# Near-bias loads placed behind key block 2, and the second sample softmax done in three parts, in a hybrid decoder layer

**Profile.** The page is one execution under the profiler, slowest core; times in us unless marked ns, Lnnn a source line. Parts: engine busy times, 40 slices in busy tenths (PEclk is TensorE's granted clock), DMA queues, the critical chain, the costliest instruction groups (busy, mean ns, idle before and its releaser), DMA issues.

```text
span 1371.0 us, 17800 instructions
## 1 busy us (share of the span) xinstructions
PE 1225.5 (89%) x6825; PEld 692.9 (51%) x6825; DVE 384.1 (28%) x764; ACT 235.7 (17%) x514; POOL 189.4 (14%) x282
## 2 busy tenths in 40 slices
PE   4999959899999999999999997998887888877976
PEld 2344434375767676788888555343333333322432
DVE  3479866521323233200000225311111001010104
ACT  3121234322323232100000122000000000000002
POOL 2323423200101011100000001101011000010000
PEclk9999989999999999999999998899999999999998
DMA  9969998972645542552104626899999999999975
GB/s 352 363 220 319 321 388 315 372 312 62 245 159 175 126 120 55 158 146 77 62 0 160 254 31 182 327 404 423 424 423 422 427 425 424 424 422 424 424 306 199
DMA packets 116152, 372.59 MB, mean 272 GB/s; under 512 B 10948, under 2 KB 56533, under 8 KB 96622
## 3 DMA queue, kind: packets, MB, share of 16 engines
q1 hardware_dynamic: 93664, 308.96, 58.7%
q0 software_dynamic: 19280, 55.49, 11.9%
q10 hardware_dynamic: 3134, 7.16, 1.7%
HBM read 359.29 MB, written 22.36 MB: 278 GB/s over the span
## 4 chain that ended last, share of the span: by engine, by line
PE 65%; DMA 25%; DVE 4%; SPq 3%; ACT 2%; issue 2%; POOL 0%; ACTq 0%; POOLq 0%; DVEq 0%
PE ps L1675 62%; DMA ring<-in_w_exp_up 20%; PE ps L1686 2%; DMA ring<-in_cache_k 2%; DMA ring<-in_cache_v 1%; SPq L450 1%; SPq L452 1%; DMA work<-in_x_prompt 1%; DVE work L1370 1%; DMA h_rows<-ring 1%; DVE work L1664 0%; SPq L476 0%; DVE work L1669 0%; DVE ring L1158 0%; ACT hx L698 0%
## 5 line engine op out<-in xcount | busy, mean ns | idle before, releaser
L1675 PE MATMUL ps<-ring,work 128*64 128x512 f32 (+3 forms) x1952 | 448.5, 597 | 70.1 <-DMA ring<-in_w_exp_up 48.2
L1675 PEld LDWEIGHTS ps<-ring,work 128*64 128x64 f32 (+2 forms) x1952 | 159.9, 144 | 323.4 <-issue 269.8
L1675 PE MATMUL ps<-ring,hx 128*32 128x256 f32 (+3 forms) x1584 | 275.4, 449 | 16.6 <-DVE ring L1158 7.3
L1675 PEld LDWEIGHTS ps<-ring,hx 128*32 128x32 f32 (+1 forms) x1584 | 158.9, 147 | 115.5 <-issue 79.1
L1675 PE MATMUL ps<-hx,ring 128*128 128x272 f32 x768 | 180.7, 395 | 0.6 <-DVE work L1370 0.6
L1675 PEld LDWEIGHTS ps<-hx,ring 128*128 128x128 f32 x768 | 146.3, 191 | 31.8 <-DVE work L1370 1.1
L1675 PE MATMUL ps<-work,ring 128*128 128x272 f32 (+2 forms) x464 | 97.7, 369 | 0.7 <-ACT ring L990 0.7
L1629 DVE TENSOR_TENSOR work<-work,ps 128x256 f32<-128x256 f32 x32 | 13.5, 421 | 280.4 <-ACT work L1028 280.4
L1675 PEld LDWEIGHTS ps<-work,ring 128*128 128x128 f32 (+1 forms) x464 | 81.4, 188 | 18.6 <-issue 2.7
L1686 PE MATMUL ps<-cst,work 128*128 128x128 f32 (+4 forms) x349 | 65.6, 306 | 27.4 <-DMA work<-in_norm_g 7.7
L1028 ACT ACTIVATE work<-ps 128x256 f32<-128x256 f32 x32 | 12.3, 384 | 434.7 <-PE ps L1675 434.7
(11 more groups left out here) (306 smaller groups left out, 761.4 us busy)
## 6 DMA issues: line engine op xcount, KB each, us to landing
ring<-in_w_exp_down SPq DMA_DIRECT2D x32, 2048.0 KB, 22.6
ring<-in_w_exp_gate SPq DMA_DIRECT2D x31, 2048.0 KB, 17.8
ring<-in_w_exp_up SPq DMA_DIRECT2D x31, 2048.0 KB, 22.2
ring<-in_w_ada SPq DMA_DIRECT2D x12, 2048.0 KB, 23.0
ring<-in_cache_k SPq DMA_DIRECT2D x64, 256.0 KB, 9.5
ring<-in_cache_k POOLq DMA_DIRECT2D x64, 256.0 KB, 6.5
ring<-in_cache_v SPq DMA_DIRECT2D x64, 256.0 KB, 11.1
ring<-in_cache_v POOLq DMA_DIRECT2D x64, 256.0 KB, 6.5
```

The costliest lines, as they stand in the source:

```text
L1675: return pe.matmul(out, lhsT, rhs, start=start, stop=stop, **k)
```

**Starting point.**

| | before |
|---|---|
| median of 3 runs | 1369.53 us (1369.01 to 1375.62) |
| profiled execution, its own time | 1372.72 us |
| span of the profile | 1371.0 us |
| TensorE matmul busy | 1225.5 us, 89% |
| VectorE busy | 384.1 us, 28% |
| ScalarE busy | 235.7 us, 17% |
| GpSimd busy | 189.4 us, 14% |
| moved by DMA, mean over the span | 372.59 MB, 272 GB/s |

**Reference program.**

```python
def moba_sequence(q, k, v, rel_bias, offset):      # for the prompt offset 0, for a sample 2048
    ...
    gate = jnp.einsum('hqd,hnd->hqn', q_c, k_mean)                 # k_mean: mean of each block of 256 keys
    _, sel = lax.top_k(jnp.where(is_past, gate, -jnp.inf), n_sel)  # 3 blocks for each query and head
    ...
    logit_sel = jnp.einsum('hqd,hqnkd->hqnk', q_c, k_sel) * scale + bias_sel
    ...
    logit_own = jnp.einsum('hqd,hkd->hqk', q_c, k_own) * scale + rb_t[:, t5_bucket(dist_own)]
    ...
    p = jax.nn.softmax(logits, axis=-1)
    ...
    out = jnp.einsum('hqnk,hqnkd->hqd', p_sel, v_sel) + jnp.einsum('hqk,hkd->hqd', p_own, v_own)

def one(a):                                        # for each of the 8 sample sequences
    qb, kn, vn, pages = a
    k_past = cache_k[layer, pages].reshape(past_len, A_HEADS, A_HEAD_DIM)
    v_past = cache_v[layer, pages].reshape(past_len, A_HEADS, A_HEAD_DIM)
    ...
    return moba_sequence(qb, k_full, v_full, rel_bias, past_len)
```

**Modification.** It has two parts. In GpSimd's order of issue all eight near-bias loads stand behind the odd pages of key block 2, instead of one behind each of the key blocks 8 to 15. The softmax of the second half of the samples, which VectorE did in steps 0 (ranking of blocks, biases, maximum) and 1 (normalisation), is spread: ranking in step 0, biases at the end of step 1, maximum at the end of step 2, normalisation at the end of step 3. ScalarE's exponent of that half moves from step 0 to step 3, and the turning of its weights begins at step 4 instead of 2. Its wait on the freed bank is written for the new steps; a wait of ScalarE on its own earlier copy goes.

```diff
-        TURN_AT, SELECT_AT = 2, 10
+        TURN_AT, SELECT_AT = 4, 10
...
             for i in range(KEY_BLOCKS):
                 half_pages("k", i)
-                if i >= 8:
-                    a = i - 8
+                for a in range(P // COPIES if i == 2 else 0):
                     src = bass.AP(tensor=bias_dram.tensor, offset=P - 1 - COPIES * a, ap=[[TAB - 1, COPIES], [COPIES * TAB, AH], [1, 2 * P]])
                     pool.dma_start(near[COPIES * a:COPIES * a + COPIES], src).then_inc(s("near_in"), 16)
...
-                if z == 0:
-                    act.wait_ge(*after("cT_kept"))
+                if z == 3:
                     exponent(1)
...
-            def softmax_max(g):
-                logit = logits[g]
+            gate, comb = st[:, 80:88], st[:, 88:96]
+
+            def blocks_ranked(g):
                 dve.wait_ge(s("sc_taken"), 4 * g + 4)
...
+            def biases_added(g):
+                logit = logits[g]
                 near_part = logit[:, PAST - PAGE:PAST]
...
-                dve.tensor_reduce(st[:, 48:49], logit, AX.X, ALU.max, negate=True).then_inc(s("l_max"), 1)
+
+            def row_max(g):
+                dve.tensor_reduce(st[:, 48:49], logits[g], AX.X, ALU.max, negate=True).then_inc(s("l_max"), 1)
...
                 if n == 9:
-                    softmax_max(0)
+                    blocks_ranked(0)
+                    biases_added(0)
+                    row_max(0)
...
                 if z == 0:
-                    softmax_max(1)
-                if z == 1:
-                    softmax_norm(1)
+                    blocks_ranked(1)
                 if 1 <= z <= UNITS:
...
+                if z == 1:
+                    biases_added(1)
+                if z == 2:
+                    row_max(1)
+                if z == 3:
+                    softmax_norm(1)
...
             def later_weights_turned(q):
                 pe.wait_ge(s("l_norm"), 2)
                 pe.wait_ge(s("pr_T"), 5 + q)
-                if q >= 2:
-                    pe.wait_ge(s("p_ov"), q - 1)
+                pe.wait_ge(s("p_ov"), q + TURN_AT - 3)
```

More of the change, by code:

```diff
@@ L1194, in own_logits @@
                 last.then_inc(*done("own_taken"))
-            def softmax_max(g):
-                logit = logits[g]
+            gate, comb = st[:, 80:88], st[:, 88:96]
+            def blocks_ranked(g):
                 dve.wait_ge(s("sc_taken"), 4 * g + 4)
-                gate, comb = st[:, 80:88], st[:, 88:96]
-                link(dve.tensor_reduce(gate, grid(logit[:, 0:PAST], NBLK), AX.X, ALU.add))
+                link(dve.tensor_reduce(gate, grid(logits[g][:, 0:PAST], NBLK), AX.X, ALU.add))
                 c0, c1 = grid(cmp8[:, 0, 0:64], 8), grid(cmp8[:, 1, 0:64], 8)
```

**Effect.** The kernel now needs 0.64% less time.

| | before | after |
|---|---|---|
| median | 1373.54 us (1369.01 to 1375.62, 6 runs) | 1363.28 us (1359.42 to 1365.35, 6 runs) |
| profiled execution, its own time | 1372.72 us | 1363.37 us |
| span of the profile | 1371.0 us | 1361.7 us |

The ratio is 0.9936, with a 95% interval of 0.9916 to 0.9956: 8.8 us less by the ratio (6.0 to 11.5 us). The runs of before are its first three and three more.

What follows compares the result with a forecast made beforehand. The prediction took transfers and TensorE to bound the page stage in turn. It summed 5 us at the last key block and 4 us of later value waits to 9 us, giving 1360.5 us, between 1354 and 1368.

Steps and rivals of the forecast that it cites:

- Near-bias loads cost about 10 us of transfers: Page stage, 114 to 161 us: full DMA engines move 324 instead of 390 GB/s, some 10 us if near loads alone cause it.
- The moved loads fall into a stretch whose end is nearly free of transfers: Behind key block 2, the near loads fall into the stretch to 80 us, so the last key block lands sooner.
- 5 us at the last key block: End of the keys: VectorE's 3.23 us wait and about as long for two blocks ahead, counted as 5 us, bounded by TensorE's work.
- TensorE's wait for the normalised weights moves, to some 7 us at step 4: Value stream: the 6.02 us wait goes, but later weights make TensorE wait some 7 us at step 4, returning most of it.
- Two value blocks free their slots sooner, worth about 4 us of later waits: Value stream: earlier slots remove the 263 GB/s gap over 20 us and later waits for values, about 4 us in sum.

**Why the prediction was right.**

The kernel took 8.8 us less (6.0 to 11.5 us). The main cause: the stretch from the first key blocks to the end of the attention is 6.7 us shorter in the profiles (207.7 instead of 214.4 us), and nothing behind it takes that back (1091.4 instead of 1092.1 us to the end of the span). Another 1.85 us between the two profiles lie ahead of this stretch, and their cause is not shown. Two causes of similar size make up the gain: the late key blocks are no longer held up by slow bias loads (with only these moved the kernel took 3.0 us less), and the value stream no longer pauses for the softmax (with only that changed it took 3.3 us less).

- *Near-bias loads cost about 10 us of transfers.* The prediction took that from the lower rate during the keys, and it held. Issued into a nearly idle stretch the loads kept all DMA engines full for some 9 us, for 1.05 MB. With the load order alone changed, the stretch of the later key blocks is 8.6 us shorter (104.15 to 95.56 us), and VectorE no longer waits for the last blocks. The rate there rose from 324 to 346 GB/s and not to 390; the engines were no longer always full (share 0.97), and whether anything else holds the rate down is not shown.
- *The moved loads fall into a stretch whose end is nearly free of transfers.* This was the weak step: the prediction put no cost on the new place. The stretch to 80 us is free at its end, from about 69 us in the kernel before, but the loads are issued at 59 to 63 us, where pages of key blocks 1 and 2 are still on their way. At the lower rate those pages land late: VectorE waited 5.16 us for block 1, and the stretch of the first key blocks grew from 20.45 to 25.94 us. With the loads held back until two key blocks were transposed it was 20.45 us again, and the time 11.6 us below the kernel before instead of 8.8 us, though the intervals of the two overlap a little.
- *5 us at the last key block.* The size was about right by luck: the stretch of the later blocks gained 8.6 us, more than the 5 us, and 4.1 to 5.5 us, put at nothing, were paid at the first blocks. With the load order alone changed, the kernel took 0.9978 of the time before (0.9965 to 0.9992), 3.0 us less.
- *TensorE's wait for the normalised weights moves, to some 7 us at step 4.* It was 7.73 us there, against 6.02 us before. VectorE finished the last other work of step 3 ahead of time and then idled 2.74 us for ScalarE's exponent. TensorE idled through the wait; its granted clock averaged 0.62 of full speed from 200 to 210 us, between its levels of 1.2 and 2.4 GHz, and the values behind the wait took 3.33 us instead of the 1.92 us of the same matmuls elsewhere. That cost is not new: behind the wait of the kernel before they took 3.35 us.
- *Two value blocks free their slots sooner, worth about 4 us of later waits.* Value blocks 1 and 2 were used before the wait instead of behind it, the rate from 200 to 220 us rose from 263 to 351 GB/s, and the 5.3 us of waits for values at the end of the attention vanished. With the softmax alone changed, the stretch from the last key fold to the end of the attention is 3.8 us shorter and the kernel took 0.9976 of the time before (0.9963 to 0.9988), 3.3 us less. A longer wait on TensorE was worth it, because it no longer stopped the transfers: from 200 to 210 us they ran at 386 GB/s instead of 276.

5 + 4 = 9 us was forecast and 8.8 us measured (6.0 to 11.5 us). So close a match is partly luck: in the 5 us a larger gain and an unforeseen cost nearly cancel, and the two parts measured alone give 3.0 and 3.3 us. The 2.5 us between their sum and 8.8 us are within the intervals, and no run accounts for them.

**What to carry to other kernels.**

A wait on the busiest engine is best judged by what it starves: here TensorE's wait for the softmax weights grew from 6.02 to 7.73 us and the kernel became 3.3 us faster by that part alone, since two transfer slots came free ahead of it. Before a small load is moved "into a gap", compare the moment of its issue with what is in flight then, not with the middle of the gap: between 59 and 63 us the bias loads met pages that were needed next; some 14 us later they met nearly idle engines, and the kernel took 11.6 us less than before instead of 8.8 us. A load's price is the time for which it fills the DMA engines, and the rate of a stretch at full share shows it, not its bytes.

**What the runs showed of the hardware.**

Loads to 16 neighbouring partitions filled all DMA engines (share 1.0) at a low rate: eight of them, 1.05 MB, took some 9 to 10 us when almost alone, about 105 to 117 GB/s, while key pages to 128 partitions ran at 389 GB/s right behind them. Together with pages the full engines moved 172 GB/s from 64 to 68 us; with the same bytes written to 16 partitions eight apart they moved 248 GB/s in the same 4 us. The Trainium skill, SBUF — State Buffer, section "Door 1: The DMA port swizzle", says that the rate depends on how many of 16 ports the partitions reach, and gives 104 GB/s for partitions 0 to 15. The 105 to 117 GB/s of the nearly idle stretch agree with it; the rates beside pages are mixtures and cannot be held against it. Whether a layout over all 16 ports would make these loads as fast as the pages was not tried.
